# Value products of the sample stage with the shares as weights and 512 moving columns of state rows

**Trace summary.** The page is one execution under the profiler, slowest core; times in us unless marked ns, Lnnn a source line. Parts: engine busy times, 40 slices in busy tenths (PEclk is TensorE's granted clock), DMA queues, the critical chain, the costliest instruction groups (busy, mean ns, idle before and its releaser), DMA issues. The chain is left out here.

```text
span 3638.4 us, 48431 instructions
## 1 busy us (share of the span) xinstructions
PE 3375.8 (93%) x18024; PEld 2862.2 (79%) x18024; DVE 1327.8 (36%) x3384; ACT 1070.4 (29%) x2169; POOL 664.5 (18%) x614
## 2 busy tenths in 40 slices
PE   7899999999999999899999689999994899979799
PEld 7777777777777787899999466777773899979787
DVE  5212232222322223213222366666641444433333
ACT  5322222222222222212222345656662111110121
POOL 0000000000000000000000145656673333223200
PEclk9999999999999999999999789999996677789899
DMA  4533133331332331223333200100014687455343
GB/s 137 163 110 116 47 112 118 120 109 52 118 101 94 113 111 43 66 82 123 130 128 108 92 11 18 22 19 20 18 30 158 230 273 264 162 187 198 119 138 119
DMA packets 249025, 398.47 MB, mean 110 GB/s; under 512 B 41257, under 2 KB 202121, under 8 KB 243193
## 3 DMA queue, kind: packets, MB, share of 16 engines
q1 hardware_dynamic: 230992, 233.72, 21.5%
q0 software_dynamic: 15856, 161.36, 12.6%
q10 hardware_dynamic: 1960, 0.48, 0.1%
HBM read 314.78 MB, written 168.80 MB: 133 GB/s over the span
## 5 line engine op out<-in xcount | busy, mean ns | idle before, releaser
L107 PE MATMUL dil_J<-all_xT_hi,dil_w_hi 128*128 128x512 f32 x1152 | 474.5, 412 | 13.1 <-DVE dil_w_lo L712 12.3
L109 PE MATMUL dil_J<-all_xT_hi,dil_w_lo 128*128 128x512 f32 x1152 | 455.4, 395 | 0.0
L108 PE MATMUL dil_J<-all_xT_lo,dil_w_hi 128*128 128x512 f32 x1152 | 454.8, 395 | 0.0
L1324 POOL TENSOR_TENSOR mla_p_lo<-mla_p,mla_p_hi 128x512 fp32r<-128x512 f32 (+1 forms) x320 | 361.5, 1133 | 288.1 <-ACT mla_p_hi L1416 283.2
L107 PE MATMUL gate_ps<-all_xT_hi,gate_w_hi 128*128 128x416 f32 x960 | 339.9, 354 | 9.2 <-DVE gate_w_lo L988 9.2
L108 PE MATMUL gate_ps<-all_xT_lo,gate_w_hi 128*128 128x416 f32 x960 | 337.3, 351 | 0.0
L109 PE MATMUL gate_ps<-all_xT_hi,gate_w_lo 128*128 128x416 f32 x960 | 337.1, 351 | 0.0
L737 DVE CUSTOM_DVE_ANT_0 dil_sm<-dil_S,dil_bias 128x256 f32<-128x256 f32 (+1 forms) x384 | 125.0, 363 | 500.6 <-PE dil_S L829 426.8
L683 ACT ACTIVATE dil_sm<-dil_sm,dil_neg 128x256 f32<-128x256 f32 (+1 forms) x384 | 156.6, 455 | 478.4 <-DVE dil_neg L743 478.4
L107 PEld LDWEIGHTS dil_J<-all_xT_hi,dil_w_hi 128*128 128x128 f32 x1152 | 218.4, 190 | 66.7 <-DVE dil_w_lo L712 12.4
L109 PEld LDWEIGHTS dil_J<-all_xT_hi,dil_w_lo 128*128 128x128 f32 x1152 | 216.9, 188 | 50.1
(11 more groups left out here) (284 smaller groups left out, 6513.2 us busy)
## 6 DMA issues: line engine op xcount, KB each, us to landing
out_win_sample<-in_state_win POOLq DMA_DIRECT2D x8, 8128.0 KB, 27.3
smp_kv<-in_state_win SPq DMA_DIRECT2D x72, 512.0 KB
scr_gates<-gate_out POOLq DMA_DIRECT2D x24, 1040.0 KB, 4.7
smp_qb<-scr_hs SPq DMA_DIRECT2D x32, 768.0 KB, 16.1
dil_raw<-in_w_in SPq DMA_DIRECT2D x36, 512.0 KB, 4.1
proj_gm<-scr_gates SPq DMA_DIRECT2D x40, 416.0 KB, 3.3
out_win_sample<-in_state_win POOLq DMA_DIRECT2D x8, 1984.0 KB, 11.7
scr_oa<-dil_rec SPq DMA_DIRECT2D x192, 66.0 KB, 1.6
```

Of the source, the lines that this page charges most:

```text
L107: pe.matmul(out, w[0], x[0], start=first, stop=False)
L108: pe.matmul(out, w[0], x[1], start=False, stop=False)
L109: return pe.matmul(out, w[1], x[0], start=False, stop=last)
L1324: pool.tensor_tensor(pl[b][:, q0:512], p[:, b, q0:512], ph[b][:, q0:512].bitcast(F32), ALU.subtract).then_inc(p_lo, 1)
```

**Timings so far.**

| what | value |
|---|---|
| median of 3 runs | 3645.72 us (3634.71 to 3664.23) |
| the profiled execution's own time | 3640.26 us |
| its span | 3638.4 us |
| PE, PEld busy | 93%, 79% of the span |
| DVE, ACT, POOL busy | 36%, 29%, 18% |
| mean granted TensorE clock | 0.936 |
| sample stage | about 2775 to 3200 us |

**Task.**

```python
def _dilated_sample(q, k_all, v_all, n_buf, window, dil, slopes):
    ...
    kg, vg = k_all[:, idx_c], v_all[:, idx_c]
    bias = -slopes[:, None] * (dil * steps).astype(jnp.float32)[None, :]
    s = jnp.einsum('bthd,btjhd->bhtj', q, kg).astype(jnp.float32) * A_SCALE + bias[:, None, :]
    s = jnp.where(valid, s, -jnp.inf)
    lse = jax.nn.logsumexp(s, axis=-1)
    p = jnp.exp(s - lse[..., None]).astype(vg.dtype)
    o = jnp.einsum('bhtj,btjhd->bthd', p, vg)
    return o, jnp.moveaxis(lse, 1, 2)
...
# the three groups' outputs are merged, weighted by their softmax denominators;
# beside it, latent attention of the samples over 32 pages of 128 cached positions, whose scores are
    s_past = (jnp.einsum('bthc,bkc->bhtk', q_lat, ckv_past)
              + jnp.einsum('bthr,bkr->bhtk', q_pe, kpe_past)).astype(jnp.float32)
```

**Modification.** The shares of a token (32 rows: token and head) become the weights, zero outside that token's own 8 columns, and 512 columns of state values (8 heads of 64) move; all four tokens accumulate into one product of 32 rows by 512 columns. VectorE multiplies it by a mask that keeps each row's own head, sums over heads and adds the own row's part, and TensorE turns the result in the next sequence's loop, from where VectorE copies it. ScalarE instead of VectorE copies the turned rotary pages.

```diff
-        pT = m.sb("pT", [P, NG, R])
-        ownT = m.sb("ownT", [P, R])
+        STEP = NG * R + H
+        pT = m.sb("pT", [P, DT * STEP])
+        same = m.sb("same", [R, H])
+        diag = m.sb("diag", [R, H, HD])
+        val = m.sb("val", [R, HD])
...
+                def totals(b):
+
+                    dve.wait_ge(pv_ready, (b + 1) * DT)
+                    dve.tensor_tensor(diag[:, :, :], pO.rearrange("p (h d) -> p h d", h=H),
+                                      same[:, :].unsqueeze(2).to_broadcast([R, H, HD]), ALU.mult).then_inc(picked, 1)
+                    dve.wait_ge(picked, b + 1)
+                    dve.tensor_reduce(val[:, :], diag[:, :, :].rearrange("p h d -> p d h"), AX.X, ALU.add)\
+                        .then_inc(summed, 1)
+                    dve.wait_ge(summed, b + 1)
+                    waits(dve, own_turned, b)
+                    for half in range(2):
+                        last = dve.tensor_tensor(own[:, half, :], own3[:, 0, :], val[:, :], ALU.add)
+                    last.then_inc(own_free, 1)
...
                 def outputs(b):
-                    dve.wait_ge(ownT_out, b + 1)
-                    dve.wait_ge(pv_ready, (b + 1) * DT)
+                    dve.wait_ge(own_turned, b + 1)
                     for h in range(2):
                         r = slice(h * HD, (h + 1) * HD)
-                        dve.tensor_tensor(oT[r, :, b * DT:(b + 1) * DT],
...
+                        dve.tensor_copy(oT[r, :, b * DT:(b + 1) * DT],
+                                        tO[r, :].rearrange("p (k c s) -> p c k s", k=DT, c=4)[:, :, :, h])\
+                            .then_inc(o_added, 1)
...
-                        dve.wait_ge(s["x_turned"], n + 1)
-                        waits(dve, s["s_ready"], n - 1)
-                        dve.tensor_copy(pTt[k % 2][:, :], X[:, (k % 2) * P:(k % 2) * P + P]).then_inc(s["x_out"], 1)
...
+                        if k == 1 and b:
+                            outputs(b - 1)
...
-                    outputs(b)
+                    totals(b)
                     dve.wait_ge(s["exped"], b + 1)
                     dve.tensor_reduce(psumx[:, :], pr[:, :, :].rearrange("p g r -> p r g"), AX.X, ALU.add)\
                         .then_inc(s["p_summed"], 1)
...
+                        act.wait_ge(s["x_turned"], n + 1)
+                        act.activation(pTt[k % 2][:, :], X[:, (k % 2) * P:(k % 2) * P + P], ACT.Copy)\
+                            .then_inc(s["x_out"], 1)
...
-                    for c in range(4):
-                        to = tk * H + 2 * c
-                        for g in range(NG):
-                            last = pe.matmul(pO[:, to:to + 2], kv[u % KVB][:, g, 1, c * P:(c + 1) * P],
-                                             pT[:, g, to:to + 2], start=g == 0, stop=g == NG - 1)
+                    for g in range(NG):
+                        at = tk * NG * R + g * R
+                        last = pe.matmul(pO, pT[:, at:at + R], kv[u % KVB][:, g, 1, :],
+                                         start=tk == 0 and g == 0, stop=tk == DT - 1 and g == NG - 1)
                     last.then_inc(pv_ready, 1)
...
+                        if k == 1 and b:
+                            turn_outputs(b - 1)
```

More of the change, by code:

```diff
@@ L1774, in stage_samples @@
         A = m.ps("A", [P, 512])
-        tS, tP, tO, pO = A[:, 0:NG * P], A[:, NG * P:NG * P + NG * R], A[:, NG * P + NG * R:512], A[:, 0:R]
+        tS, tP, pO, tO = A[:, 0:NG * P], A[:, NG * P:NG * P + NG * R], A[0:R, :], A[:, 0:R]
         bias_in = m.sem("bias_in")
@@ L1785, in stage_samples @@
             m.sem(n) for n in ("maxed", "negated", "a_exped", "inverted", "scaled", "p_turned", "pT_out"))
-        own_mult, own_added, own_turned, ownT_out, pv_ready, o_added, selfm = (
-            m.sem(n) for n in ("own_mult", "own_added", "own_turned", "ownT_out", "pv_ready", "o_added", "selfm"))
+        pT_zeroed, same_set, picked, summed = (m.sem(n) for n in ("pT_zeroed", "same_set", "picked", "summed"))
+        own_mult, own_added, own_turned, own_free, pv_ready, o_added, selfm = (
+            m.sem(n) for n in ("own_mult", "own_added", "own_turned", "own_free", "pv_ready", "o_added", "selfm"))
         gz_in, a_gated, b_gated, a_stored, b_stored = (
@@ L1812, in _ @@
                     f = b % 2
-                    waits(sp, own_added, (b - 1) * 3)
+                    waits(sp, own_added, (b - 1) * 2)
                     for which in range(3):
@@ L1858, in _ @@
                     pool.memset(qz[f][:, :, :], 0.0).then_inc(s["zeroed"], 1)
+                pool.memset(pT[:, :], 0.0).then_inc(pT_zeroed, 1)
                 def gather(b):
@@ L1915, in _ @@
                 dve.tensor_copy(at[:, :], atf[:, :]).then_inc(s["at_ready"], 1)
+                dve.tensor_reduce(same[:, :], ident[0:R, 0:R].rearrange("p (k h) -> p h k", h=H), AX.X, ALU.add)\
+                    .then_inc(same_set, 1)
                 dve.wait_ge(s["loaded"], 16 * 8)
+                dve.wait_ge(same_set, 1)
                 dve.wait_ge(s["ones_set"], 2)
@@ L1947, in own_scores @@
                     dve.wait_ge(selfm, b + 1)
-                    waits(dve, own_added, b * 3)
+                    waits(dve, own_added, b * 2)
                     dve.tensor_reduce(stat[:, 0:NG], selfp[:, :, :], AX.X, ALU.add).then_inc(own_scored, 1)
@@ L1973, in shares @@
                     dve.wait_ge(scaled, b + 1)
-                    waits(dve, own_turned, b)
                     for g in range(NG):
@@ L1978, in shares @@
                     dve.wait_ge(own_mult, (b + 1) * 3)
[L1979 to L1983, removed]
+                    dve.tensor_tensor(own3[:, 0, :], own3[:, 0, :], own3[:, 1, :], ALU.add).then_inc(own_added, 1)
@@ new lines, in shares @@
+                    dve.wait_ge(own_added, b * 2 + 1)
+                    dve.tensor_tensor(own3[:, 0, :], own3[:, 0, :], own3[:, 2, :], ALU.add).then_inc(own_added, 1)
+                def totals(b):
[10 more added lines that the diff above has]
+                    last.then_inc(own_free, 1)
@@ L1985, in outputs @@
                 def outputs(b):
-                    dve.wait_ge(ownT_out, b + 1)
-                    dve.wait_ge(pv_ready, (b + 1) * DT)
+                    dve.wait_ge(own_turned, b + 1)
                     for h in range(2):
                         r = slice(h * HD, (h + 1) * HD)
-                        dve.tensor_tensor(oT[r, :, b * DT:(b + 1) * DT],
-                                          pO[r, :].rearrange("p (k c s) -> p c k s", k=DT, c=4)[:, :, :, h],
-                                          ownT[r, :].rearrange("p (k c s) -> p c k s", k=DT, c=4)[:, :, :, h],
-                                          ALU.add).then_inc(o_added, 1)
+                        dve.tensor_copy(oT[r, :, b * DT:(b + 1) * DT],
+                                        tO[r, :].rearrange("p (k c s) -> p c k s", k=DT, c=4)[:, :, :, h])\
+                            .then_inc(o_added, 1)
@@ L1997, in _ @@
                     for k in range(NGP):
-                        n = b * NGP + k
-                        dve.wait_ge(s["x_turned"], n + 1)
-                        waits(dve, s["s_ready"], n - 1)
-                        dve.tensor_copy(pTt[k % 2][:, :], X[:, (k % 2) * P:(k % 2) * P + P]).then_inc(s["x_out"], 1)
                         if b == 0 and k < DT - 1:
@@ L2046, in _ @@
                         .then_inc(s["ol_scaled"], 1)
+                outputs(DB - 1)
                 dve.wait_ge(gz_in, 16)
@@ L2091, in _ @@
                     act.wait_ge(p_turned, b + 1)
-                    act.wait_ge(own_turned, b + 1)
                     waits(act, pv_ready, b * DT)
-                    act.activation(pT[:, :, :], tP.rearrange("p (g r) -> p g r", g=NG), ACT.Copy).then_inc(pT_out, 1)
-                    waits(act, o_added, b * 2)
-                    act.activation(ownT[:, :], tO, ACT.Copy).then_inc(ownT_out, 1)
+                    if b == 0:
+                        act.wait_ge(pT_zeroed, 1)
+                    act.activation(pT[:, :].rearrange("p (k x) -> p k x", k=DT)[:, :, 0:NG * R]
+                                   .rearrange("p k (g r) -> p k g r", g=NG)[:, :, :, 0:H],
+                                   tP.rearrange("p (g k h) -> p k g h", g=NG, k=DT), ACT.Copy).then_inc(pT_out, 1)
                     act.wait_ge(s["top_turned"], b + 1)
@@ L2159, in turn_shares, with turn_outputs @@
                     last.then_inc(p_turned, 1)
-                    pe.wait_ge(own_added, b * 3 + 3)
-                    waits(pe, ownT_out, b)
+                def turn_outputs(b):
+                    pe.wait_ge(own_free, b + 1)
                     pe.transpose(tO, own[:, :, :].rearrange("p a d -> p (a d)"), ident[0:R, 0:R])\
@@ L2168, in values @@
                         pe.wait_ge(pT_out, b + 1)
-                        pe.wait_ge(ownT_out, b + 1)
                     pe.wait_ge(kv_in[u % KVB], kv_count(u))
-                    for c in range(4):
```

(9 more changed lines are left out.)

**Effect.** The kernel now needs 0.63% more time.

The changed kernel took 3682.16 us (median of 20 runs, 3672.45 to 3687.53), against 3657.9 us for the kernel before in 20 runs beside it (3634.71 to 3686.99): a ratio of 1.0063, 95% interval 1.0046 to 1.0079. It is slower by 0.6%. (The prediction started from the first three of the 20 runs of the kernel before, whose median was 3645.72 us.) The profiled execution took 3675.1 us, its span is 3673.5 us.

A forecast was written before the change was run, and what follows sets the result against it. TensorE was taken to set the sample stage's sequence of about 46 us; faster products less new idling give 39 to 40. Eight savings of 6 to 7 us plus some 3 make 50 to 55: 3594 us, range 3566 to 3638.

The forecast's parts named there:

- about 5 us of new idling: Sample stage, behind the latent products: TensorE waits for VectorE's scaling of the latents, about 5 us per sequence.
- Value products with 512 moving columns: Sample stage: 24 records of 512 columns replace 96 a sequence, taking 10 to 11 us instead of 20.
- the feared case: 512-column value products stay at half clock, take 20 us; VectorE adds 1 to 2 us; about 3658 us; no own chance.
- Latent products 1 to 2 us less: Latent products behind the value products: a clock that no longer falls saves 1 to 2 us a sequence.
- VectorE's chain outlasts the latent products: Mask product and reduction (about 1.7 us), two additions, exponentials' reduction and three dots precede latent scaling: about 5 us idling.
- ScalarE's copies of the turned rotary pages: Sample stage: ScalarE idles enough to take over the eight copies.
- Transfers, about 38 us a sequence: DMA in the sample stage, over 0.8 busy in most of the period, leaves room for about 38 us a sequence.
- The sum: A sample-stage sequence falls from about 46 to 39 to 40 us; the kernel comes to 3594 us.
- Its last step: 6 to 7 us saved eight times, and some 3 us more at the last sequence: 50 to 55 us.

**Why the prediction was wrong.**

The prediction was 3594 us, faster by 1.4%; the change measured 3682.16 us, slower by 0.6%.

- *The main cause.* The change lets TensorE idle 4.4 us per sequence, shortly behind the latent products, until VectorE has scaled them. In that idle time the granted clock falls from 1.00 to 0.50 (from 2.4 to 1.2 GHz), and the loop over the pages behind it, with as much TensorE work as before, runs at half clock from end to end: 26.5 instead of 14.7 us. Over the profiled sample stage the seven loops lost 82.5 us and the longer waits 26.9 (31.1 against 4.2 us), while the value products gave back 58.0 us (158.3 to 100.3) and the latent products 17.9 (75.1 to 57.2): 33.5 us more, and the two profiled executions differ by 34.8. The medians of 20 runs differ by 24, as the profiled execution of the kernel before (3640.26 us) was faster than all but one of its 20. With unread products that keep TensorE at work in the same wait, everything else as in the change, the kernel took 3587.92 us (ratio 0.9816 to the kernel before, 0.9760 to 0.9872). With a wait of 3.7 to 5.2 us put into the kernel before, by two more reductions on VectorE, it took 3752.51 us against 3647.17, and its loop 26.0 us at 0.50.
- *The step that failed.* The prediction foresaw the wait ("about 5 us of new idling") with its cause and about its size, but counted it only at its own length. It took for granted that the page loop keeps the clock of 1.00 that its rows showed. In the kernel before, that clock came over from the latent products with at most 1.15 us of idling between; the change put 4.4 us there, and the loop measured 26.5 us at 0.50. The prediction did ask what half clock would cost, but only in the value products, where it did not last.
- *Value products with 512 moving columns: 10 to 11 instead of 20 us.* Right in mechanism. At full clock they take 11.05 us in the kernel with the wait filled; in the change itself 12.24, as they begin at half clock out of the slow loop (0.69 in their first 4.2 us). The clock rises in them, so the feared case, in which they stay at half, did not come.
- *Latent products 1 to 2 us less.* Right: 9.25 became 7.60 us, at 1.00 instead of 0.81.
- *VectorE's chain outlasts the latent products.* Right. The product with the mask takes 0.68 us and the reduction over heads 1.01, together the 1.7 us that were forecast (the row that the prediction took for them gives 1.9); both additions take 0.34. The chain from the last value product to the scaled latents grew from 10.9 to 12.5 us, while the latent products got 1.7 us shorter; so the wait went from 1.15 to 4.38 us. The largest part of the chain is three dots for the next sequence's dilated scores, 5.2 us, and 2.0 us for which the third waits for a product of GpSimd.
- *ScalarE's copies of the turned rotary pages.* Harmless in the change, as predicted: TensorE's waits for them come to 0.2 us in its whole stage, and the loop that contains them ran at 14.1 us when the clock was kept. With the wait filled, TensorE once waited 1.2 us for such a copy, and the clock fell behind it.
- *Transfers, about 38 us a sequence.* With the wait filled they were 0.94 busy over a sequence of 37.8 us, and one product of GpSimd waited 2.1 us for state rows; so they come close to a limit there, though no run tests it.
- *The sum.* Without the fall of the clock it holds: with the wait filled a sequence comes to 38 us (11.05 + 7.57 + 5.07 + 14.13) where 39 to 40 were forecast, and the kernel to 3588 us where 3594 were. Its last step is a little off: eight times 6 to 7 us and 3 more are 51 to 59 us, not 50 to 55.
- *Moving the wait is not removing it.* With one VectorE operation of the change, the third dot, put behind the scaling of the latents, TensorE's wait there fell to 0.7 us, yet the kernel took 3653.22 us, no faster than the one before (ratio 1.0011, 0.9982 to 1.0039). TensorE now came 2.5 us too early to the turn of the dilated scores, in the middle of the loop, and in six loops of seven the rest of the loop ran at 0.50.

The Trainium skill ("TensorE: Matmul & The Clock Gate", in "HAM oscillation — how this bites in real kernels") tells of a kernel whose clock falls anew in every tile because each wait for data throttles it. The traces here agree on the fall: 1.00 in the latent products, 0.50 in the loop behind 4.4 us of waiting.

The Trainium skill says on that page, in "Part 1: The HAM clock gate (the "warmup" mystery)", that activity releases the throttle. Here that came late: the loop, for 26.5 us without a gap in its records, stayed at 0.50, and the clock rose only in the value products behind it; for this loop the measurement differs from what the Trainium skill says.

Two things are not settled. One is how little idle time is safe: a wait of 2.5 us cost the clock in some loops and left it in another of the same kernel, and with the wait filled the clock fell in a loop with waits of only 0.9 and 1.2 us, while the kernel before kept it through waits of up to 1.15 us. The other is why the loop, at work without a gap, does not bring the clock back itself.

**What to carry to other kernels.**

Price a new wait of TensorE twice: its length, and the work behind it at half clock until something has been seen to lift the clock again; ask of each stretch at full clock which work ahead of it put it there. Where a faster engine comes early to an engine that works in order, look at what stands in that engine's queue ahead of the one small operation that is waited for, and at the next place where the two meet. To tell a cost of waiting from a cost of the clock, fill the wait with work that nobody reads: here that alone gave back some 90 us.

**What the runs showed of the hardware.**

- A stretch of TensorE work can go on without a gap and stay at half clock throughout: the page loop took 26 us at 0.50 behind a wait. The same loop begun at 1.00 stayed there in all seven sequences of the kernel before, whose longest wait inside it was 0.6 us.
- The clock can also fall without idle time. The old value products, with two moving columns, began at 1.00 behind such a loop and were at 0.50 two microseconds later (columns of the stretches above):

```profile
2988.95:2990.00 1.05, 1.05 (x12) 1.05 (x10) 0.95 (x3) 0.00 (x0) 0.00 (x0) 1.00 1.04 258
...
2991.00:2992.00 1.00, 1.00 (x7) 1.00 (x6) 0.57 (x1) 0.00 (x0) 0.00 (x0) 0.50 1.02 246
```

- A record of a plain 32-bit product with 512 moving columns follows the one before by 0.43 us at full clock (12 weight loads 0.43 us apart in the changed kernel's last two tokens), near the 412 ns of the first projection's records.
